# The softmax maximum of the 768-key attentions is taken in two parts

### What does this kernel compute?

```python
def softmax_attend(q, kvs, s_spec, o_spec, scale):
    s = jnp.concatenate([jnp.einsum(s_spec, q, k, ...) for k, _ in kvs], axis=-1) * scale
    p = jax.nn.softmax(s, axis=-1)
    ...
# neighbourhood_attend: a bias is added to the scores of the token keys, none to those of the context keys
# diff_attend: two score maps, two softmaxes
    w = p[:, :, 0] - lam * p[:, :, 1]
```

### Which lines change?

In wide attentions VectorE waits for a lane's first 512 scores, adds the bias if there is one, and takes their maximum; then it waits for the last 256, takes their negated maximum, and joins the two by a third operation of one column. The order of the lanes stays: lane 0 is finished before lane 1 is begun. TensorE's order is unchanged, but for one more semaphore increment per lane.

```diff
@@ -1006,8 +1006,7 @@
                                 for n, (q, k) in enumerate(pieces):
                                     m = pe.matmul(scores(att, i, lane)[:, lo:hi], q, k[:, lo:hi],
                                                   start=n == 0, stop=n == len(pieces) - 1)
-                                if hi == st["nk"]:
-                                    m.then_inc(*mark("scores_done", (S, i, lane)))
+                                m.then_inc(*mark("scores_done" if hi == st["nk"] else "scores_first", (S, i, lane)))
                     o = att["ends"].get(i - 3)
                     if o is not None and groups[o]["diff"] is not None:
                         b = groups[o]["bank"]
@@ -1806,16 +1805,25 @@
                         st = steps[i]
                         for lane in range(2):
                             ps = scores(att, i, lane)
+                            c = (2 * i + lane) % 4
+                            if att["wide"]:
+                                dve.wait_ge(*at("scores_first", (S, i, lane)))
+                                for n, (a, b, bias) in enumerate(st["adds"][lane]):
+                                    own("bias_step", (S, i, lane, n),
+                                        nc.vector.tensor_tensor(ps[:, a:b], ps[:, a:b], bias, ALU.add))
+                                nc.vector.tensor_reduce(BMAX[:, c:c + 1], ps[:, 0:512], AX.X, ALU.max)
+                                dve.wait_ge(*at("scores_done", (S, i, lane)))
+                                own("bias_step", (S, i, lane, "rest"),
+                                    nc.vector.tensor_reduce(NMAX[:, c:c + 1], ps[:, 512:st["nk"]], AX.X, ALU.max, negate=True))
+                                nc.vector.scalar_tensor_tensor(NMAX[:, c:c + 1], BMAX[:, c:c + 1], -1.0, NMAX[:, c:c + 1],
+                                                               ALU.mult, ALU.min).then_inc(*mark("neg_max", (S, i, lane)))
+                                continue
                             dve.wait_ge(*at("scores_done", (S, i, lane)))
-                            c = (2 * i + lane) % 4
                             free = [0, st["nk"]]
                             for n, (a, b, bias) in enumerate(st["adds"][lane]):
                                 if bias.shape[1] == 1:
                                     own("bias_step", (S, i, lane, n),
                                         nc.vector.tensor_scalar(ps[:, a:b], ps[:, a:b], bias, None, ALU.add))
-                                elif att["wide"]:
-                                    own("bias_step", (S, i, lane, n),
-                                        nc.vector.tensor_tensor(ps[:, a:b], ps[:, a:b], bias, ALU.add))
                                 else:
                                     own("bias_step", (S, i, lane, n), nc.vector.tensor_tensor_reduce(
                                         ps[:, a:b], ps[:, a:b], bias, 1.0, TAKEN, ALU.add, ALU.max, BMAX[:, c:c + 1]))
```

More of the change, by code:

```diff
@@ L432, in build @@
                      "lin_done", "raw_copied", "raw_squared", "v_copied", "blk_done", "blk_std", "qk_step",
-                     "rot_done", "rope_step", "scores_done", "bias_step", "neg_max", "exp_done", "mix_step", "sum_recip", "recip_turned", "recip_copied",
+                     "rot_done", "rope_step", "scores_first", "scores_done", "bias_step", "neg_max", "exp_done", "mix_step", "sum_recip", "recip_turned", "recip_copied",
                      "group_turned", "pt_copied_act", "pt_copied_dve", "pv_done", "o_step", "o_squared", "sub_sum",
```

### What does the profiler show before the change?

How to read it: one execution, slowest core, us unless ns; L and a number is a source line. 1 busy time by engine, 2 the same in 40 slices (tenths; PEclk the granted TensorE clock), 3 DMA queues, 4 the chain that set the end, 5 groups by cost and what they waited for, 6 DMA issues and landing times.

```text
span 3844.0 us, 49821 instructions
## 1 busy us (share of the span) xinstructions
PE 3587.7 (93%) x19478; PEld 2836.8 (74%) x19478; DVE 1780.4 (46%) x2946; ACT 1623.8 (42%) x2660; POOL 1651.4 (43%) x1066
## 2 busy tenths in 40 slices
PE   6999877999999899879999999999999999989998
PEld 4765555788899776557888666977887667878886
DVE  6754644442243674744362386353114476252114
ACT  5446645442355437633433235434222334443222
POOL 2644331444478644313444352524444442524442
PEclk8999987999999899989999999999999999999998
DMA  8433220333356622203333321412332221413331
GB/s 248 119 94 99 89 69 27 103 99 93 93 154 176 146 82 89 88 28 96 99 94 93 75 72 39 132 50 83 95 97 77 74 61 50 126 45 93 98 94 60
DMA packets 642464, 355.55 MB, mean 92 GB/s; under 512 B 70469, under 2 KB 614841, under 8 KB 642233
## 3 DMA queue, kind: packets, MB, share of 16 engines
q1 hardware_dynamic: 630451, 339.67, 31.4%
q10 hardware_dynamic: 11782, 12.71, 1.1%
HBM read 346.28 MB, written 6.05 MB: 92 GB/s over the span
## 4 chain that ended last, share of the span: by engine, by line
PE 84%; DVE 8%; ACT 3%; issue 2%; DMA 1%; POOL 1%; ACTq 0%; DVEq 0%; SPq 0%
PE psum L848 67%; PE psum L1007 5%; PE psum L1031 3%; PE psum L1049 2%; ACT work L1405 1%; PE psum L924 1%; DVE neg_max L1827 1%; PE psum L1078 1%; PE psum L956 1%; PE psum L887 1%; PE psum L977 1%; PE psum L1056 1%; DVE work L1706 1%; PE psum L1211 1%; PE psum L880 1%
## 5 line engine op out<-in xcount | busy, mean ns | idle before, releaser
L826 POOL TENSOR_TENSOR w_lo<-w_raw,w_hi 128x1024 fp32r<-128x1024 f32 (+3 forms) x1016 | 1589.7, 1583 | 2097.2 <-ACT w_hi L1274 2096.9
L848 PE MATMUL psum<-h_hi,w_hi 128*128 128x512 f32 (+1 forms) x3024 | 1159.7, 383 | 66.3 <-DVEq L1666 29.5
L848 PE MATMUL psum<-h_lo,w_hi 128*128 128x512 f32 (+1 forms) x3024 | 1124.4, 372 | 0.0
L848 PE MATMUL psum<-h_hi,w_lo 128*128 128x512 f32 (+1 forms) x3024 | 1124.2, 372 | 0.0
L1274 ACT ACTIVATE w_hi<-w_raw 128x1024 fp32r<-128x1024 f32 (+1 forms) x626 | 655.1, 1047 | 721.4 <-PE psum L848 628.8
L848 PEld LDWEIGHTS psum<-h_hi,w_hi 128*128 128x128 f32 x3024 | 580.7, 192 | 212.0 <-issue 47.0
L848 PEld LDWEIGHTS psum<-h_lo,w_hi 128*128 128x128 f32 x3024 | 582.9, 193 | 99.8 <-issue 9.1
L848 PEld LDWEIGHTS psum<-h_hi,w_lo 128*128 128x128 f32 x3024 | 581.1, 192 | 96.9
L848 PE MATMUL psum<-hid_hi,w_hi 128*128 128x512 f32 (+1 forms) x1040 | 392.2, 377 | 2.0 <-POOL w_lo L826 2.0
L848 PE MATMUL psum<-hid_lo,w_hi 128*128 128x512 f32 (+1 forms) x1040 | 391.2, 376 | 0.0
L848 PE MATMUL psum<-hid_hi,w_lo 128*128 128x512 f32 (+1 forms) x1040 | 391.1, 376 | 0.0
(11 more groups left out here) (212 smaller groups left out, 3890.6 us busy)
## 6 DMA issues: line engine op xcount, KB each, us to landing
w_raw<-in_w_up_dram SPq DMA_DIRECT2D x132, 512.0 KB, 3.8
w_raw<-in_w_ff_dram SPq DMA_DIRECT2D x128, 512.0 KB, 4.0
w_raw<-in_w_in_dram SPq DMA_DIRECT2D x92, 512.0 KB, 3.8
w_raw<-in_w_ada_dram SPq DMA_DIRECT2D x80, 512.0 KB, 3.9
w_raw<-in_w_down_dram SPq DMA_DIRECT2D x48, 512.0 KB, 4.1
w_raw<-in_w_mkv_dram SPq DMA_DIRECT2D x32, 512.0 KB, 4.1
w_raw<-in_w_down_dram SPq DMA_DIRECT2D x24, 384.0 KB, 3.5
w_ada_first<-in_w_ada_dram SPq DMA_DIRECT2D x4, 2048.0 KB, 19.4
```

Source lines behind the costliest of these rows:

```text
L826: m = nc.gpsimd.tensor_tensor(WL[:, c % NSPLIT, k:k + step, :], RAW[:, c % NRAW, k:k + step, :], WH[:, c % NSPLIT, k:k + step, :].bitcast( ...
L848: m = pe.matmul(out_ap, lhs(a, k), rhs(b, k), start=(k == 0 and n == 0), stop=(k == nk - 1 and n == 2))
```

### How fast was the old version?

| | |
|---|---|
| time, median of 3 runs | 3846.23 us (3844.26 to 3849.02) |
| the profiled execution | 3845.96 us, span 3844.0 us |
| TensorE busy | 3587.7 us (93%) |
| VectorE busy | 1780.4 us (46%) |
| ScalarE busy | 1623.8 us (42%) |
| maxima of the scores, L1827, all attentions | 184.4 us in 256 operations |
| exponentials, L1405, all attentions | 226.3 us |

### What was expected?

The loop of scores, maxima and exponentials was taken to bound the differential steps, TensorE the plain ones. Differential 12 us plus bias 2 us gave about 14, taken as 12 for partial hiding: 3858 us, 8 in 10 between 3848 and 3868.

### What happened to the run time?

Run time went up by 1.5%.

The kernel became slower: 3905.36 us (median of 4 runs, 3899.25 to 3911.06) against 3847.62 us (4 runs, 3844.26 to 3849.05) for the kernel before on the same chip. The ratio is 1.0151 with a 95% interval of 1.0133 to 1.0169: about 58 us more, where 12 us were forecast. The profiled execution took 3905.95 us.

What follows compares the result with a forecast made beforehand.

Steps and rivals of the forecast that it cites:

- differential steps: Last 16 steps of each layer: at most 0.15 us won, about 0.5 us later each; about 24 of 32 pay, 12 us.
- the term for the joining operation: Per lane in the wide attentions, the small operation combining the two partial maxima was taken to last 0.158 us.
- The plain steps: First 16 steps of each layer, 32 in all: pay nothing while TensorE is full (busy 48.97 of 50 us).
- The price of the split: Two reductions (0.68 and 0.42 us) plus combining: about 1.21 us per lane for 0.87; sum over steps about 14 us.
- the 16 with a bias: Steps that add a bias: early addition of 0.70 us covers most of the cost; 0.1 us more each, 2 us.
- The other side that was named: Better overlap: bias steps win 0.5 us each, differential steps unchanged, 3838 us; chance of over 0.2% faster 0.05.

### Why was the prediction wrong?

**The main cause.** The change adds to each lane a joining operation that takes two one-column inputs from SBUF. While GpSimd runs its subtraction of the modulation weights, which reads SBUF too and lasts 2.36 us, this operation does not proceed: 65 of 160 lasted up to 2.08 us instead of 0.16 us, each until the end of a subtraction, 81 us in all. With one of the two inputs moved to PSUM and all else left as changed, none was held and the kernel took 3850.93 us against 3844.06 us before. With the operation added alone to the unsplit maximum it took 3912.98 us. About 51 of the 58 us go with this wait, and 7 us are left for the split.

By TensorE's busy time, not all of the 51 us is waiting. TensorE, with the same 19478 matmuls, is busy for 3608.1 us instead of 3587.7 us, 20 us more, and for 3585.5 us with the operand in PSUM. In the differential steps of layer 0 its mean granted clock (a mixture of its two levels, 2.4 and 1.2 GHz, as a share of the higher) is 0.88 before, 0.82 in the changed kernel and 0.90 with the operand in PSUM, in this order (length of the stretch, TensorE's busy time, the other engines, clock):

```profile
429.60:526.00 96.40, 79.09 (x575) 47.35 (x574) 66.64 (x97) 61.95 (x110) 38.66 (x16) 0.88 0.30 88
446.90:561.00 114.10, 89.30 (x576) 54.47 (x576) 90.59 (x161) 63.93 (x109) 38.32 (x16) 0.82 0.25 73
435.80:536.00 100.20, 79.69 (x576) 48.17 (x575) 74.15 (x161) 63.35 (x110) 38.76 (x16) 0.90 0.29 84
```

In the changed kernel TensorE idled 24.8 us of this stretch instead of 17.3 us, and it was busy 10 us longer with the same work. The slower clock came and went with the holding; that the idle time brought it down was not tested by itself.

**The step that failed** is the term for the joining operation: "the small combining operation takes 0.158 us". That is right for it alone, but the prediction took a duration from another attention as if it held beside any other engine. In the changed kernel the operation took 0.67 us on average (the 65 held ones 1.41 us), and ScalarE's exponentials waited 117.1 us for it. The row that it came from gave 158/158/683 ns: four times the median as maximum, for one column. The timeline of the kernel before shows one of the longest, VectorE at 3141.59 us, beside an operation of GpSimd:

```profile
3140.98 1.27 POOL L801 TENSOR_TENSOR qk_t<-qk_t 128x512 f32<-128x512 f32 x1
...
3141.59 0.68 DVE L1832 SCALAR_TENSOR_TENSOR neg_max<-bias_max,neg_max 128x1 f32<-128x1 f32 x1
```

GpSimd's ends at 3142.25, and the held operation at 3142.27. The warning was in the trace, and the prediction has no term for GpSimd, which has only 1% of the chain that ended last on the page of the kernel before.

**Why the collision comes in so many steps.** GpSimd's subtraction is released by ScalarE's split of the weights, which follows a step's exponentials; TensorE's next scores are released by the same exponentials. So in one plain step of the changed kernel the subtraction (356.60 us) starts 0.30 us after the maximum of lane 0 (356.30), and the joining operation of that lane (357.36) comes 0.76 us into it and lasts 1.62 us. 55 of the 65 held operations are those of lane 0.

**The plain steps.** The prediction said that they pay nothing while TensorE is full. Wrong for the changed kernel: they pay 11.9 us, since a hold of up to 1.9 us is more than their slack. The premise was also read too widely: TensorE is full in the last plain steps of layer 0 (27.00 of 27 us from 350 to 377 us), but was busy for only 52.05 of 60 us from 290 to 350 us, in plain steps too. Between the second exponentials of successive plain steps the median was 5.43 us before, 6.49 us in the changed kernel and 5.44 us with the operand in PSUM, so for the work that was counted the reasoning held in the typical step. In sum the plain steps with the operand in PSUM take 85.8 us against 86.6 us in layer 1, but 114.4 us against 111.0 us in layer 0, where the kernel before with GpSimd's subtraction made short took 114.3 us too; that difference stays open.

**The price of the split** was put at 14 us by the sum, with reductions of 0.68 and 0.42 us. They took 0.691 and 0.415 us, so the sizes were right. The sum for a lane has a slip: 0.68 + 0.42 + 0.158 less 0.08 us is 1.18 us, not 1.21; the 0.6 us for two lanes follows from 1.18. A differential step shows the mechanism as it was described, in the kernel with the joining operand in PSUM (timeline of TensorE, VectorE and ScalarE):

```profile
484.41 1.56 PE L1007 MATMUL psum<-qk_t 32*128 32x512 f32 x8 [0.93 <-ACT work L1404]
...
484.89 1.02 DVE L1864 SCALAR_TENSOR_TENSOR work<-work,diff_coef 128x768 f32<-128x768 f32 x1
...
485.95 0.69 DVE L1814 TENSOR_REDUCE bias_max<-psum 128x1 f32<-128x512 f32 x1
...
488.14 0.15 DVE L1818 SCALAR_TENSOR_TENSOR neg_max<-bias_max,psum 128x1 f32<-128x1 f32 x1
...
488.33 0.90 ACT L1404 ACTIVATE work<-psum,neg_max 128x768 f32<-128x768 f32 x1
```

VectorE mixes until 485.91, so the early part of the maximum starts at 485.95, 1.54 us after the scores, where the whole maximum started 1.66 us after them before (478.08 - 476.42): 0.12 us won. The second exponential starts 3.92 us after the scores, before 3.55 us (479.97 - 476.42): 0.37 us lost per such step, against the 0.5 us that were forecast. The medians over all 32 differential steps say the same: 3.93 us against 3.55 us. All 32 together pay 6.2 us instead of 12, so not every step pays in full; the 16 with a bias pay 1.6 us instead of 2. By the whole time the split cost 7 us where the operand lay in PSUM, and 16.6 us where GpSimd's subtraction was short both with and without the split, so the forecast of 14 us is neither confirmed nor refuted.

**The other side that was named**, overlapping reductions that win 0.5 us in the bias steps, did not come: even without the holding, with the operand in PSUM, these steps took 52.6 us a layer against 51.8 us before.

On such a collision the Trainium skill, in "SBUF — State Buffer", section "Who interferes with whom", says that a VectorE instruction with two SBUF inputs contends with a GpSimd instruction that reads SBUF, and that a reduction on this chip never does. The traces agree: 65 of 160 joining operations held with two SBUF inputs, 0 of 160 with one, and the reductions between 0.675 and 0.694 us with GpSimd running or not.

### What carries over to other kernels?

Before a small operation is put on the path, look where its operands lie and what GpSimd does at that moment: an operation of 0.16 us cost up to 2.1 us here, and moving one operand of it to PSUM took nearly all of that away. A maximum far above the median, for instructions of one shape, is a reason to look at the other engines' timelines at that time, and an engine that has next to no share of the chain can still set the length of an operation that is on it. Splitting a reduction to start earlier gains next to nothing where the engine that reduces is itself busy until the data are there (0.12 us per differential step here, for 0.37 us lost).

### What did the runs show of the hardware that was not expected?

- VectorE's operation on one column with both inputs in SBUF lasted up to 2.076 us beside a GpSimd subtraction of 2.36 us; it ended within 0.06 us of GpSimd's end in 65 of 65 cases. With one input in PSUM it lasted 0.154 to 0.158 us in all 160.
- The profile counts the holding as busy time of the held engine, not as a wait: VectorE's busy time rose by 117 us, of which 81 us are such time.
- The kernel before had such holdings already in the wide attentions: a VectorE subtraction of 128x512 with two SBUF inputs took 2.83 and 2.81 us beside a GpSimd subtraction, and 0.71 and 0.72 us when GpSimd's was made short; a multiplication of 128x512 took 1.53 and then 0.75 us. The kernel before became 6.5 us faster by the short subtraction (interval of the ratio 0.9975 to 0.9997); these three are shorter by 5.0 us together, and how much of the 6.5 us that makes was not tested by itself.
- TensorE did the same 19478 matmuls in 3587.7 us of busy time before and in 3608.1 us where VectorE was held, with a mean granted clock of 0.88 and 0.82 in the differential steps of layer 0.
